# Expert steps of a mixture layer: both down units ahead of the turning of the gated rows

**Profile.** The page is one execution under the profiler, slowest core; times in us unless marked ns, Lnnn a source line. Parts: engine busy times, 40 slices in busy tenths (PEclk is TensorE's granted clock), DMA queues, the critical chain, the costliest instruction groups (busy, mean ns, idle before and its releaser), DMA issues.

```text
span 2364.3 us, 28286 instructions
## 1 busy us (share of the span) xinstructions
PE 2346.8 (99%) x11214; PEld 1954.4 (83%) x11214; DVE 1699.3 (72%) x1496; ACT 1413.9 (60%) x1372; POOL 36.0 (2%) x23
## 2 busy tenths in 40 slices
PE   9999999999999999999999999999999999999998
PEld 7788888888788888888888888878888888888887
DVE  7655555856999899989898989876466556547554
ACT  5544444665777777777777777755645445564542
POOL 1000000001000000000000000000010000001000
PEclk9999999999999999999999999999999999999999
DMA  8455555434999999999999999954344554434552
GB/s 296 148 188 170 200 189 178 161 125 181 353 361 365 358 355 376 365 355 371 367 369 345 370 365 371 356 196 178 116 152 178 184 190 186 170 107 169 196 178 107
DMA packets 82034, 587.85 MB, mean 249 GB/s; under 512 B 9280, under 2 KB 9424, under 8 KB 11376
## 3 DMA queue, kind: packets, MB, share of 16 engines
q1 hardware_dynamic: 81040, 582.11, 66.7%
q0 software_dynamic: 864, 3.93, 0.4%
HBM read 584.94 MB, written 1.05 MB: 248 GB/s over the span
## 4 chain that ended last, share of the span: by engine, by line
PE 95%; DVE 3%; ACT 1%; issue 1%; DVEq 0%; ACTq 0%
PE U L1768 15%; PE U L1770 14%; PE U L1769 14%; PE Y L1768 14%; PE Y L1770 14%; PE Y L1769 14%; PE T L2048 1%; PE Y L2018 1%; PE T L1938 1%; PE T L2312 1%; DVE w_lo L1093 1%; PE T L1927 1%; PE U L2034 1%; PE Y L2021 1%; ACT w_hi L700 0%
## 5 line engine op out<-in xcount | busy, mean ns | idle before, releaser
L1093 DVE TENSOR_TENSOR w_lo<-raw,w_hi 128x2048 fp32r<-128x2048 f32 x212 | 484.5, 2289 | 224.5 <-ACT w_hi L700 221.9
L700 ACT ACTIVATE w_hi<-raw 128x2048 fp32r<-128x2048 f32 x214 | 410.1, 1922 | 224.5 <-PE Y L1770 108.8
L1768 PE MATMUL U<-w_hi,x_hi 128*128 128x512 f32 x1312 | 514.8, 392 | 1.8 <-DVE x_lo L1145 0.6
L1770 PE MATMUL U<-w_lo,x_hi 128*128 128x512 f32 x1312 | 511.0, 389 | 0.0
L1769 PE MATMUL U<-w_hi,x_lo 128*128 128x512 f32 x1312 | 510.8, 389 | 0.0
L1531 DVE TENSOR_TENSOR w_lo<-arena,w_hi 128x2048 fp32r<-128x2048 f32 x192 | 437.9, 2291 | 51.4 <-ACT w_hi L949 51.1
L949 ACT ACTIVATE w_hi<-arena 128x2048 fp32r<-128x2048 f32 x192 | 368.2, 1918 | 110.8 <-PE U L1770 69.1
L1768 PE MATMUL Y<-w_hi,t_hi 128*128 128x512 f32 x1000 | 396.7, 397 | 0.6 <-DVE w_lo L1531 0.5
L1770 PE MATMUL Y<-w_lo,t_hi 128*128 128x512 f32 x1000 | 390.4, 390 | 0.0
L1769 PE MATMUL Y<-w_hi,t_lo 128*128 128x512 f32 x1000 | 389.6, 390 | 0.0
L1531 DVE TENSOR_TENSOR w_lo<-raw,w_hi 128x2048 fp32r<-128x2048 f32 x144 | 329.0, 2291 | 40.4 <-ACT w_hi L949 40.2
(11 more groups left out here) (275 smaller groups left out, 2153.7 us busy)
## 6 DMA issues: line engine op xcount, KB each, us to landing
arena<-in_w_expert SPq DMA_DIRECT2D x192, 1024.0 KB, 6.2
raw<-in_w_expert SPq DMA_DIRECT2D x144, 1024.0 KB, 6.1
raw<-in_w_layer SPq DMA_DIRECT2D x126, 1024.0 KB, 4.8
raw<-in_w_first SPq DMA_DIRECT2D x88, 1024.0 KB, 4.9
arena<-in_mem SPq DMA_DIRECT2D x2, 1024.0 KB, 4.8
arena<-in_gv POOLq DMA_DIRECT2D x1, 1536.0 KB, 9.9
h<-in_x SPq DMA_DIRECT2D x2, 512.0 KB, 5.4
raw<-in_w_first SPq DMA_DIRECT2D x2, 512.0 KB, 5.4
```

The costliest lines, as they stand in the source:

```text
L700: act.activation(w_hi[:, s, :], raw[:, s, :], ACT.Copy).then_inc(hi_ready, 1)
L1093: dve.tensor_tensor(w_lo[:, s, :], raw[:, s, :], w_hi[:, s, :].bitcast(F32), ALU.subtract).then_inc(lo_ready, 1)
L1768: pe.matmul(acc, a_hi, b_hi, start=first, stop=False)
L1770: return pe.matmul(acc, a_hi, b_lo, start=False, stop=last)
```

**Starting point.**

| | us |
|---|---|
| median of three runs | 2365.95 |
| profiled execution, its own time | 2366.09 |
| its span, first to last instruction | 2364.3 |
| PE busy (matmuls) | 2346.8 |
| DVE busy | 1699.3 |
| ACT busy | 1413.9 |
| expert loop, from the first up matmul to the last down matmul | 582.5 to 1553.7 |

**Computes.**

```
logits = x @ w_router                      # 256 x 8, the best two per token, softmax over them
for e in range(8):
    a, b = split(x @ w_in[e])              # 1024 -> 2 x 3584
    y = y + gates[:, e] * ((silu(a) * b) @ w_out[e])   # 3584 -> 1024
```

**Patch.** Both down units of step g - 1 now stand behind the up units of step g, ahead of the put-backs, the gathering and the turning; the second one no longer stands behind the turning. All waits stay with the work that they guard, and ACT's, DVE's, SP's and POOL's programs are the same.

```
                     e_up(g)
                     if g >= 1:
-                        e_down(g - 1, (0,))
+                        e_down(g - 1, (0, 1))
                     if s in back_steps(e):
...
                     for q in range(4):
                         last = pe.transpose(T[:, g % 2, q * P:(q + 1) * P], pr[:, 0, q * P:(q + 1) * P], ident)
                     last.then_inc(e_tf, 1)
-                    if g >= 1:
-                        e_down(g - 1, (1,))
                 e_down_last()
```

**Estimate beforehand.** PE's queue was taken to bound the kernel. Output steps 2.24, fill steps 1.2 and 2.25, step 1 0.44 and the end 2.73 gave 8.86 us on 2365.95: 2374.8, range 2368.5 to 2379.0.

**Outcome.** The kernel needs nearly the same time, 0.38% more.

The kernel after takes 2374.86 us (median of six runs, 2374.64 to 2375.1), the kernel before, run beside it, 2366.01 us (six runs, 2365.63 to 2366.69): 8.85 us more, a ratio of 1.0038 with a 95% interval of 1.0028 to 1.0048. The forecast was 2374.8. The profiled execution of the kernel after took 2375.1 us, 9.0 more than that of the kernel before.

What follows compares the result with a forecast made beforehand.

Steps and rivals of the forecast that it cites:

- PE as the bound: In the expert loop PE's queue sets the time: matmuls start 0.227 us apart without gaps; added idle time counts.
- Rival (1): The loop's stalls are absorbed, only step 1 and the end are left: 3.2 us, 2369.1; chance 0.10.
- sixteen stalls: PE waits for late w_lo in seven output, six one-pair fill and three two-pair fill steps: 2.24 + 1.2 + 2.25 us.
- The turning's own price: On PE: 0.44 us per turning, the same straight ahead of an up unit, so 0 change.
- Rival (3): The turning gets cheaper, as pr has longer to be ready: 11.3 us come back, 2363.5; chance 0.05.
- Who gets late: On ACT and DVE the turning's readers start 2.72 us later; plain and put-back steps cost 0, output and fill steps stall.
- Rival (2): All steps get late, t_hi coming later than at step 0; at 0.5 us later 15 more, 2390; chance 0.08.
- The restart: After a late start PE's next matmul comes 0.34 instead of 0.227 us later: 0.11 more lost per stall.
- The end: In the last step the moved turning delays the last w_lo and the tail by 2.73 us; 2.32 on PE alone.
- The sum: Over the whole kernel: 2.24 + 1.2 + 2.25 + 0.44 + 2.73 = 8.86 us.
- output steps: Second step of experts 1 to 7: the fourth unit's w_lo is 0.32 us over, seven times, 2.24 us.
- step 1: The turning, before inside PE's wait for a w_lo, now comes behind that wait: 0.44 us, once.

Runs made afterwards that it cites:

- late_undone: Kernel after, with the old order back in the sixteen steps whose conversions were forecast late (fill steps, first steps of experts 1 to 7); 2369.3 us.
- third_first: Kernel after, with the third up unit's conversions queued ahead of t_hi and t_lo on ACT and DVE in steps 1 to 54; 2369.0 us.
- rest_only: Kernel after, with the old order back in late_undone's sixteen steps, step 1 and the last step; the other 37 turnings stay moved; 2366.04 us.
- one_product_later: Kernel after, with the turnings of steps 1 to 54 three matmuls (0.68 us) later, inside the next step's first up unit; 2400.16 us.
- half_ahead: Kernel after, with the turning in the middle of the second down unit, after six of its twelve matmuls; 2367.91 us.
- none_ahead: Kernel after, with both down units behind the turning, which comes straight behind the up units; 2517.24 us.

**Why the prediction was right.**

**PE as the bound.** Held: the stalls that the trace shows come out in the time, and the variants without them are faster by as much. Rival (1), that the stalls are absorbed, was to give 2369.1; late_undone and third_first show that time only where the stalls have been taken away. The headroom rule of the Trainium skill's Perfetto Trace Analysis (Identifying the Most-Contended Engine) names two measures for PE, MFU (the matmul work done against the peak) and the weight loads' share; by the second, the one that the prediction tried, there would have been 17% to spare, and none of the sixteen stalls was taken up by it. Matmul starts 0.227 us apart were the better test.

**The turning's own price.** Held. In a plain step of the kernel after, PE's time line reads

```profile
1155.83 0.60 PE L2312 MATMUL T<-cst,pr 128*128 128x128 f32 x4
1156.18 0.48 PE L1768 MATMUL U<-w_hi,x_hi 128*128 128x512 f32 x1
1156.49 0.40 PE L1769 MATMUL U<-w_hi,x_lo 128*128 128x512 f32 x1
```

and the second matmul behind the turning stands 0.66 after its start, 0.67 before. Rival (3), a cheaper turning, is out by this and by rest_only.

**Who gets late.** Held, in the steps forecast and in no others: to 0.02 us in the starts below, to 0.04 us in the size of a stall. Rival (2) counts 23 plain steps; with step 55, which no up unit follows, left out there are 22. The plain step's chain on ACT and DVE, in the kernel after, with E = 1155.83 + 0.60 = 1156.43:

```profile
1156.46 0.60 ACT L992 ACTIVATE t_hi<-T 128x512 fp32r<-128x512 f32 x1 [1.24 <-PE T L2312]
...
1156.95 1.91 ACT L949 ACTIVATE w_hi<-arena 128x2048 fp32r<-128x2048 f32 x1
...
1157.46 0.68 DVE L1575 TENSOR_TENSOR t_lo<-T,t_hi 128x512 fp32r<-128x512 f32 x1
...
1158.90 4.58 DVE L1531 TENSOR_TENSOR w_lo<-arena,w_hi 128x2048 fp32r<-128x2048 f32 x2 [0.75 <-ACT w_hi L949]
```

t_hi follows at E+0.03 as at step 0, w_hi at E+0.52 (0.53 in the forecast), w_lo at E+2.47 (2.49). Rival (2), t_hi coming later than at step 0, is out; one_product_later shows what it would have cost. A step after a put-back, all engines, answers to the earlier trace rows; its E is 1122.03 + 0.60 = 1122.63:

```profile
1122.03 0.60 PE L2312 MATMUL T<-cst,pr 128*128 128x128 f32 x4
...
1122.66 0.60 ACT L992 ACTIVATE t_hi<-T 128x512 fp32r<-128x512 f32 x1 [2.14 <-PE T L2312]
...
1123.29 0.69 DVE L1575 TENSOR_TENSOR t_lo<-T,t_hi 128x512 fp32r<-128x512 f32 x1 [0.45 <-ACT t_hi L992]
...
1125.22 4.48 DVE L1531 TENSOR_TENSOR w_lo<-raw,w_hi 128x2048 fp32r<-128x2048 f32 x2
```

t_lo at E+0.66 and w_lo at E+2.59, as forecast (0.67, 0.67 + 1.92).

**The restart.** The 0.11 us per stall is read from the starts, as above, not isolated by a run. The weight load starts with its matmul at 725.29 as it did at 635.67; so the pulling ahead of weight loads that the Trainium skill describes (TensorE: Matmul & The Clock Gate, Architectural detail: the array is 16× 32×32, not 1× 128×128) does not show where the load has to wait itself. By that rule the sum was 7.1; the stalls' 5.6 us of late_undone (5.79 by the traces) agree with the 5.69 that count the 0.11 and not with 5.69 - 16 x 0.11 = 3.9.

**The end.** Forecast 2.73, traced 2.72. On PE alone the last unit is 1559.75 - 1551.25 - 6.26 = 2.24 later; the put-back is 2.75 later because DVE's queue, not PE, reaches it last: the output's remainder keeps its distance behind the last w_lo (1557.40 to 1562.81, 5.41 us; 5.40 before).

**The sum.** That 8.86 met 8.85 to 0.01 is luck: the six runs of each kernel spread over 0.5 and 1.1 us, and the two traces differ by 5.79 + 0.47 + 2.72 = 8.98. The stalls were 0.10 larger than forecast, most of it in the output steps, and step 1 lost 0.03 more. The terms, not the last digits, are what was right.

**What to carry to other kernels.**

When an instruction moves on the busy engine, look for its reader on the other engines and at what is queued behind that reader: in an in-order queue a wait for one late input holds ready work that others need sooner. Cost each such delay as excess over the margin, per kind of step, since the same 2.72 us cost 0, about 0.2, 0.3 and 0.74 us here; at the end of this loop there was no margin, and the delay was paid whole (2.72 of 2.72, and 1.31 of 1.36 in half_ahead). If the order on the busy engine must change, move the reader in its own queue with it: that alone took back 5.9 of the 8.85 us (third_first against the kernel after).

**What the runs showed of the hardware.**

Not expected was the clock's fall in none_ahead: with waits of about 2 us (113.5 us in 55) once in every step the granted clock was 0.93 in one stretch of 100 us and 1.00 in the next, and matmuls at the lower level stand behind only 19 of the turnings. The kernel's two runs lay 8 us apart, where those of each other variant lie within 1. The waits of the kernel after (1.49 us and less) left the clock at 1.00, and so did one_product_later's 59 (up to 1.5 us, 36.8 in all). Why some of none_ahead's waits were followed by slow matmuls and others not stays open.
